# Transposes of queries and keys two token tiles behind their projection, and a pause of five steps at the change of weights

**Profile.** One profiled execution on the slowest core, in us unless ns is written; L12 is line 12 of the kernel. 1 busy time (PEld: TensorE's weight loads), 2 busy tenths in 40 slices (PEclk: granted clock), 3 DMA queues, 4 the chain that ended last, 5 costly groups with the idle time before them and its releaser, 6 DMA issues.

```text
span 2189.6 us, 43748 instructions; the slowest of 8 cores (2162.9 to 2189.6 us)
## 1 busy us (share of the span) xinstructions
PE 1918.4 (88%) x15296; PEld 1148.3 (52%) x15296; DVE 1166.0 (53%) x2024; ACT 868.4 (40%) x1245; POOL 482.8 (22%) x768
## 2 busy tenths in 40 slices
PE   3998699688989999884489999999999999999996
PEld 2554366356654545453155555555555555555562
DVE  6443256265564655553356464664646646465552
ACT  2332156355556677674133132331323323233230
POOL 9300232521224242132310201102011020110202
PEclk9999899799999999977799999999999999999998
DMA  9663868765683625253944453544635446353441
GB/s 192 188 184 105 213 139 193 131 161 135 120 166 62 134 59 117 66 75 84 218 137 167 131 190 112 180 159 133 193 117 178 152 137 197 117 176 120 145 145 58
DMA packets 242886, 311.24 MB, mean 142 GB/s; under 512 B 141040, under 2 KB 178032, under 8 KB 241776
## 3 DMA queue, kind: packets, MB, share of 16 engines
q1 hardware_dynamic: 172624, 249.70, 39.0%
q0 software_dynamic: 70048, 58.73, 14.1%
HBM read 261.19 MB, written 83.89 MB: 158 GB/s over the span
## 4 chain that ended last, share of the span: by engine, by line
PE 66%; DVE 11%; issue 8%; ACT 6%; DMA 4%; SPq 2%; POOL 1%; DVEq 0%; ACTq 0%; POOLq 0%
PE ps L719 14%; PE ps L702 10%; PE ps L708 10%; PE ps L488 8%; PE ps L580 5%; PE ps L680 5%; PE ps L637 4%; PE ps L495 2%; DVE d_tt L1079 2%; PE ps L620 2%; DMA d_mx<-mixTd 2%; DVE d_aT L1038 2%; DVE d_y L1060 2%; PE ps L604 1%; ACT c_pt L782 1%
## 5 line engine op out<-in xcount | busy, mean ns | idle before, releaser
L708 PE MATMUL ps<-d_x1T,d_wb 128*128 128x512 bf16 x1408 | 336.0, 380 | 28.4 <-DVE d_aT L1038 28.4
L702 PE MATMUL ps<-d_x1T,d_wb 128*128 128x258 bf16 x2816 | 346.3, 274 | 1.3 <-POOL d_x1T L1210 1.3
L860 ACT ACTIVATE d_tt<-ps,s_pp 128x512 f32<-128x512 f32 x176 | 136.8, 777 | 500.1 <-PE ps L702 500.1
L702 PEld LDWEIGHTS ps<-d_x1T,d_wb 128*128 128x128 bf16 x2816 | 275.3, 98 | 73.3 <-issue 1.5
L719 PE MATMUL ps<-d_wfo_b,d_aT 128*128 128x512 bf16 x1408 | 305.2, 379 | 0.0
L1079 DVE SCALAR_TENSOR_TENSOR d_tt<-ps,s_pp,d_tt 128x512 f32<-128x512 f32 x176 | 132.0, 750 | 193.2 <-ACT d_tt L860 193.2
L719 PEld LDWEIGHTS ps<-d_wfo_b,d_aT 128*128 128x128 bf16 x1408 | 137.7, 98 | 166.2
L708 PEld LDWEIGHTS ps<-d_x1T,d_wb 128*128 128x128 bf16 x1408 | 131.1, 97 | 173.1 <-issue 36.4
L989 DVE TENSOR_TENSOR c_pt<-c_pt,s_m 128x1024 bf16<-128x1024 bf16 (+1 forms) x192 | 140.3, 732 | 139.2 <-ACT c_pt L782 137.9
L580 PE MATMUL ps<-c_qt,c_kt 64*128 64x64 bf16 (+3 forms) x1992 | 172.7, 228 | 21.5 <-ACT c_pt L782 16.8
L782 ACT ACTIVATE c_pt<-ps 128x1024 bf16<-128x1024 f32 (+1 forms) x192 | 184.3, 989 | 12.7 <-PE ps L580 11.1
(11 more groups left out here) (128 smaller groups left out, 2565.7 us busy)
## 6 DMA issues: line engine op xcount, KB each, us to landing
d_wb<-wfis SPq DMA_DIRECT2D x176, 512.0 KB, 4.1
a_xf<-x SPq DMA_DIRECT2D x32, 512.0 KB, 5.8
p_xs<-xTd SPq DMA_DIRECT2D x64, 256.0 KB, 4.5
d_xr<-x SPq DMA_DIRECT2D x32, 512.0 KB, 7.4
x1d<-d_y POOLq DMA_DIRECT2D x32, 512.0 KB, 5.8
d_x1r<-x1d SPq DMA_DIRECT2D x32, 512.0 KB, 4.4
out<-d_y POOLq DMA_DIRECT2D x32, 512.0 KB, 4.1
wfis<-w_fi POOLq DMA_DIRECT2D x44, 256.0 KB, 8.6
```

The costliest lines, as they stand in the source:

```text
L702: i = e.matmul(bank(2 * (n % 2) + half, 258), lhsT=w[:, dc, 0:128], rhs=x1Ts[:, dc, half * 256: half * 256 + 258], start=(dc == 0), stop=( ...
L708: i = e.matmul(bank(4 + n % 2), lhsT=w[:, dc, 128:256], rhs=x1Ts[:, dc, 1:513], start=(dc == 0), stop=(dc == 7))
L860: e.activation(out=tt_[n % 3][:], in_=AP(ps, (n % 2) * 1024 + 1, [[4096, 128], [512, 2], [1, 256]]), func=AF.Identity, scale=pp[:, 72 + c ...
```

**Old kernel.**

| what | before |
|---|---|
| median of 3 runs | 2285.62 us (2187.86 to 2408.44) |
| time of the profiled execution | 2191.17 us |
| span in its profile (slowest core) | 2189.6 us |
| spans of the 8 cores | 2162.9 to 2189.6 us |
| TensorE busy | 1918.4 us (88%) |
| VectorE busy | 1166.0 us (53%) |
| ScalarE busy | 868.4 us (40%) |
| GpSimd busy | 482.8 us (22%) |
| exponential of an attention step, L782 | x192, mean 989 ns |
| DMA | 311.24 MB, mean 142 GB/s |

**Reference program.**

```python
proj = x @ w_in                                     # x (8, 4096, 1024)
q, k, v, c_val, c_gate = jnp.split(proj, [768, 1536, 2304, 2560], axis=-1)
q = apply_partial_rope(heads(q), positions)         # 12 heads of 64; first 16 dims rotated
k = apply_partial_rope(heads(k), positions)
for window, dilation in ((128, 1), (512, 4), (2048, 16)):
    o, lse = dilated_band_attention(q, k, heads(v), dilation, window // (2 * dilation))
    ...
attn = einsum(softmax(lses), outs)
u = silu(layer_norm(depthwise_conv((c_val + b0) * sigmoid(c_gate + b1), conv_w, conv_b)))
mixed = concatenate([attn, u]) @ w_out
...                                                 # layer norm, gated MLP, layer norm
```

**Patch.** In the second stage, TT of tile T-2 (not T-1) stands behind QK and VV of tile T, and the last two transposes of a phase stand together at its end. Buffer `qk` gets a third copy, with the waits to match, in the first stage too. A new event `wf2in`, five steps behind `wf2`, must have been said before QK of tile 64 may be put into the list; no engine does anything at it.

```diff
         for T in range(32 * p, 32 * p + 32):
             atoms += [("QK", T), ("VV", T)]
-            if T > 32 * p:
-                atoms.append(("TT", T - 1))
-        atoms.append(("TT", 32 * p + 31))
+            if T > 32 * p + 1:
+                atoms.append(("TT", T - 2))
+        atoms += [("TT", 32 * p + 30), ("TT", 32 * p + 31)]
...
-        if kind == "QK" and x == 64 and ("wf2", 0) not in said:
+        if kind == "QK" and x == 64 and ("wf2in", 0) not in said:
             return False
...
             if x == 63:
-                later.append([1, ("wf2", 0)])
+                later.extend([[1, ("wf2", 0)], [6, ("wf2in", 0)]])
...
-            qk = [sb(su, "p_qk%d" % i, [128, 512], BF16) for i in range(2)]
+            qk = [sb(su, "p_qk%d" % i, [128, 512], BF16) for i in range(3)]
...
         def pe_tt(e, T):
...
-                                in_=qk[T % 2][:, c * 128:(c + 1) * 128], identity=ident[:])
+                                in_=qk[T % 3][:, c * 128:(c + 1) * 128], identity=ident[:])
...
         def act_qk(e, T):
             e.wait_ge(a_pj, 2 * T + 1)
-            if T >= 2:
-                e.wait_ge(a_qktr, T - 1)
-            e.activation(out=qk[T % 2][:], in_=bank(turn_bank[("QK", T)]), func=AF.Copy).then_inc(a_cp, 1)
+            if T >= 3:
+                e.wait_ge(a_qktr, T - 2)
+            e.activation(out=qk[T % 3][:], in_=bank(turn_bank[("QK", T)]), func=AF.Copy).then_inc(a_cp, 1)
```

More of the change, by code:

```diff
@@ L934, in dve_rot @@
             e.wait_ge(a_rp, T + 1)
-            e.tensor_tensor(out=AP(qk[T % 2], 0, [[512, 128], [64, 8], [1, 16]]), in0=a[:], in1=b[:], op=ALU.add).then_inc(a_rot, 1)
+            e.tensor_tensor(out=AP(qk[T % 3], 0, [[512, 128], [64, 8], [1, 16]]), in0=a[:], in1=b[:], op=ALU.add).then_inc(a_rot, 1)
         def dve_vv(e, T):
```

**Estimate beforehand.** TensorE, working in one fixed order where any wait holds everything behind it, was taken as the bound where the change acts. From 2187.86 us, about 9.5 us covered by the pause gave 2178 us; range 2158 to 2290 us.

**Outcome.** New time over old: 1.0044, so close to no change.

| what | before | after |
|---|---|---|
| median of 8 runs | 2188.51 us | 2195.94 us |
| range of the runs | 2185.51 to 2408.44 us | 2190.33 to 2283.26 us |
| time of the profiled execution | 2191.17 us | 2194.38 us |
| span in its profile | 2189.6 us | 2192.8 us |

The ratio after to before is 1.0044, with a 95% interval of 1.0025 to 1.0062: the change makes the kernel slower by 0.44%; 2178 us had been forecast, less than before. Some runs of every kernel here are disturbed (one die shows a lower clock); ratios and traces leave them out, which is why medians and ratios don't always tell the same.

A forecast was written before the change was run, and what follows sets the result against it.

The forecast's parts named there:

- no wait removed: TensorE's transposes: the 36.0 us of waits put down to the rotated tile's write stay; the third buffer removes nothing.
- the pause: Before tile 64's projection: five attention steps run during the last weight load, covering about 9.5 us, an estimate.
- the stall at the change of weights: TensorE at the first projection with the third set of weights: a 13.5 us wait, plus work at half clock.
- the 17.6 us of the sum: At the last weight load: 13.5 us of waiting plus about 4.1 us from full clock, to be had.
- the two bounds: Cover by five attention steps: 5 us at 0.99 us per exponential, 13.9 us at each step's share of the stage.
- the 4.1 us for the clock: During the last weight load: TensorE works 8.12 of 17 us at clock 0.50; full speed gives about 4.1 us back.
- the projections put off are paid back by the schedule's credit: In the schedule's list after the pause: the credit makes up the delayed projections; no cost in the forecast.
- a stage that ends later by five whole steps: Slower case: convolution, waiting for the last transpose, goes 13.9 us late and closes the stage, no stall hidden: 2202 us.

**Why the prediction was wrong, and where it was right.**

The forecast was 2178 us, some 0.4% less than before; the kernel after took 0.44% more. The range, 2158 to 2290 us, holds the measured 2195.94 us, but it was wide enough for either sign.

**The main cause.** The change moves the convolution, which it does not touch, against the steps of attention. The last transpose stands three steps later in the schedule's list (step 143, not 140), and every atom of the convolution, which has to wait for it, one to three steps later. In steps 192 to 224 two of the convolution's matmuls thereby come to stand in the same step as the VectorE subtraction that empties their PSUM bank; before, a step lay between. At one of the two TensorE now waits 3.16 us where it didn't wait. These 32 steps took 80.4 us in place of 72.9 us, 11.9 us of them at half clock where before there were none (means of 8 cores). The kernel before with only the convolution moved to the place that it has after took 0.39% longer (1.0039, 1.0020 to 1.0058), against 0.44% for the whole change (1.0044, 1.0025 to 1.0062). The kernel after with the convolution moved back took 0.20% longer than before (1.0020, 1.0005 to 1.0036). So the place of the convolution makes 0.24 to 0.39 of the 0.44%, by which way it is taken, and each ratio is known only to about 0.2%. What is left, up to 0.2%, wasn't located.

That the place of the convolution costs the time is shown; why this place costs more than the old one is shown only in part. The convolution has seven such places, where its next matmul needs a bank that a subtraction empties. In four of them the two stand in the same step before the change, and in four after it: two places lost the step between, and two others gained one. TensorE's waits at the seven add up to 12.6 us before and 13.2 us after (means of 8 cores). At the two that gained a step the waits fell from 3.0 to 2.2 us and from 3.7 to 1.5 us, but nothing of it shows in the time: steps 160 to 176 took 48.0 us before and 48.4 us after, steps 224 to 256 took 85.0 and 85.6 us.

**The transposes: right in mechanism.** The prediction said that they wait for the rotation of the tile just projected, because it holds their PSUM bank, whichever tile they transpose, and that a third buffer takes nothing away. TensorE's waits at the transposes went from 36.0 to 31.8 us, and with the transposes alone to 33.6 us. The Trainium skill (Perfetto Trace Analysis, Optimization Strategy) says that the same gap, repeated, can mean too little SBUF or PSUM. Here it was not SBUF: a third buffer there left the gap. That a third bank would close it, no run here shows. But the prediction took "no wait removed" for "no price": the transposes alone, without the pause, cost 0.52% (1.0052, 1.0034 to 1.0070). Some of that is the convolution again: the last transpose stands one step later, and the kernel before with only the convolution moved to the place that this gives it took 0.21% longer (1.0021, 1.0005 to 1.0036). The rest is open.

**The pause: the term was mis-sized.** The pause was to cover 9.5 us of the stall at the change of weights, half way between 5 and 13.9 us. The stall was worth nearly what the prediction said: without the third load the kernel took 0.67% less (0.9933, 0.9914 to 0.9952), about 14.7 us, against the 17.6 us of the sum. But the steps moved ahead were short: TensorE had done them 5.2 us behind the load's first issue (mean of 8 cores), so of the two bounds the lower one held. The last piece of the load landed 17.4 us behind that issue (16.6 us before), and the projection that needs it couldn't end sooner. The wait for the weights fell by 4.3 us only (12.7 to 8.4 us, mean of 8 cores), and the projections put off, coming two atoms to a step, waited 3.6 us for each other's banks. The clock stayed at half for as long as before (21.3 and 20.5 us in steps 64 to 72), so the 4.1 us for the clock weren't won either. Together, steps 64 to 72, into which the load falls, took 37.9 us for 38.5 us: 0.6 us won, where 9.5 us were forecast. On the clock, the Trainium skill (TensorE: Matmul & The Clock Gate, HAM oscillation — how this bites in real kernels) describes matmuls that run cold after waits for DMA. The traces agree: a granted clock of 0.50 while the load landed piece by piece, and of 1.00 in these steps without the load.

**The step that failed for the outcome** is "the projections put off are paid back by the schedule's credit". The credit is the budget from which the schedule pays for each atom that it puts into the list; it grows by 1.17 a step, but no higher than 4.0, and the pause runs into that cap. The projections put off were paid back only in part: the last transpose came three steps late. Worked out with the kernel's own schedule, but without the cap, it comes one step late, which is also what the transposes alone give; so two of the three steps are lost to the cap. The prediction saw that the convolution might go late, but only as a stage that ends later by five whole steps, 13.9 us; it put at nothing what the convolution's new place against the steps of attention costs, and that was 7.5 us in steps 192 to 224. The lateness itself all but vanishes: the convolution's last atom stands a single step later than before.

**What to carry to other kernels.**

In a fixed list that mixes independent streams, a change to one stream shifts all that stand behind it; look through the whole list for producer and consumer that end up in neighbouring places, also in streams that the change doesn't touch. That shows where waits come and go, but not their price: here as many such places came as went, and the kernel was slower all the same. So price the shift alone, by moving the stream without the change. A buffer takes away a wait only if it is the buffer that is waited for; here it was the bank. And a gap is hidden only by as much as the moved work lasts, and only if that work isn't paid for by a burst behind the gap.

**What was not expected of the hardware.**

The price of a wait of TensorE depends on more than its length. In steps 192 to 208 the convolution waits 1.77 us before and 1.78 us after for the same subtraction (slowest cores, before and after):

```profile
802.01 1.89 PE L637 MATMUL ps<-u_uTb,u_dg 128*128 128x512 bf16 x8 [1.77 <-DVE b_cn L1011]
```

```profile
800.73 3.14 PE L637 MATMUL ps<-u_uTb,u_dg 128*128 128x512 bf16 x8 [1.78 <-DVE b_cn L1011]
```

The eight matmuls behind it took 1.89 us before, at full clock, and 3.14 us after. Just ahead of the wait, TensorE had done eight score matmuls in the one case and four in the other, but that alone does not decide it. With the pause alone the list is the same here as after the change, and seven of the eight cores took about 1.9 us behind this wait; after the change, one core did, and the others took 2.6 to 3.5 us.

Pieces of the load landed at about the same times whether TensorE, ScalarE and VectorE stood, as before, or worked for the first 5 us or so, as after: the last one 16.4 us behind the start of step 64 before and 17.2 us after (means of 8 cores).
